# Divisions ahead of the next scores in an attention, rows between convolutions in an mLSTM mixer

### Which function is being tuned?

```python
# first block, per layer; 8 heads of 64, 256 tokens (layer 0: also 256 context tokens)
s_loc = where(col_valid, einsum('brqhd,brkchd->bhrqkc', q, k_blk) * scale + bias, NEG_INF)
s_ctx = einsum('brqhd,bkhd->bhrqk', q, kc) * scale
p = softmax(concatenate([s_loc, s_ctx], axis=-1))
o = p_loc @ v_blk + p_ctx @ vc

# third block's mixer; 8 heads
qk = silu(causal_depthwise_conv(xn @ w_in[:, :2 * QK_WIDTH], conv_w, conv_b))
ig, lf = gates[..., :8] + ig_bias, log_sigmoid(gates[..., 8:] + fg_bias)
dmat = where(causal, b[t] - b[s] + ig[s], -inf)        # b = cumsum(lf)
w = exp(dmat - max(dmat))
h = (w * (q @ k.T)) @ v / max(abs(den), exp(-m))
out = (rms(h) * head_gain * sigmoid(o_pre)) @ w_out
```

### What does the change do?

In the attention's steps, VectorE and ScalarE now do the division of an item of the step before ahead of this step's scores, where it stood behind them. The addition of the column mask to the bias table, one instruction for all 8 heads, becomes four, for two heads each: the first before the scores, each other one at the end of the first step of the pair of heads ahead of it. In the mixer, ScalarE copies the gates before it cuts a unit; VectorE makes the rows of heads 0 to 5 between the convolutions and those of heads 6 and 7 in the second slot, and in every slot does the heads' work ahead of the low part instead of behind it. VectorE's `heads_root(1)` goes out of the last slot to behind it. No arithmetic is added or taken away.

```diff
+ROWS_AT = [(0, 1), (2, 3), (4, 5), (), (6, 7)]
 # first block's attention, step(j), on ScalarE and on VectorE
                     for z in range(2):
+                        if 0 <= j - 1 < len(steps):
+                            divide(2 * j - 2 + z)
                         if j < len(steps):
                             scores(2 * j + z)
-                        if 0 <= j - 1 < len(steps):
-                            divide(2 * j - 2 + z)
+                    if j < len(steps) and steps[j][1] == 0 and steps[j][0] < 3:     # VectorE only
+                        masked(steps[j][0] + 1)
 # VectorE, ahead of the attention
+                def masked(hp):
+                    w.wait_ge(*LD["bb"].at(("bb", l)))
+                    b = BB[:, 2 * hp:2 * hp + 2].rearrange("p h i c -> p (h i) c")
+                    e.tensor_tensor(b, b, cs("colmask").unsqueeze(1).to_broadcast([128, 12, 64]), ALU.add).then_inc(
+                        *V.up(("bb", l, hp)))
                     if g == 1:
-                        w.wait_ge(*LD["bb"].at(("bb", l)))
-                        e.tensor_tensor(BB..., BB..., cs("colmask").unsqueeze(1).to_broadcast([128, 48, 64]), ALU.add)...
+                        masked(0)
-                        w.wait_ge(*V.at(("bb", l)))
+                        w.wait_ge(*V.at(("bb", l, h // 2)))
 # mixer, ScalarE
                 vo(0, lambda i: None, by_unit)
-                through()
                 w.wait_ge(*T.at("gates"))
                 e.activation(GS[0:16, :], bk("gates")[0:16, 0:256], ACT.Copy).then_inc(
                     *A.up("gates", ("free", "gates")))
+                through()
 # mixer, VectorE
                     for i, (u, t) in enumerate(order):
+                        slot(i)
                         if t:
                             through()
-                        slot(i)
...
                 def slot(i):
-                    if i < 3:
-                        rows_of(2 + 2 * i)
-                        rows_of(3 + 2 * i)
+                    if i < 2:
+                        for h in ROWS_AT[3 + i]:
+                            rows_of(h)
...
-                    if i == 11:
-                        heads_root(1)
...
                 for j in range(1, 4):
                     for s in range(2):
                         conv(j, s)
-                    through()
+                    if j == 1:
+                        through()
+                    for h in ROWS_AT[j - 1]:
+                        rows_of(h)
+                    if j > 1:
+                        through()
...
-                rows_of(0)
-                rows_of(1)
                 vo(1, lambda i: slot(i), by_unit)
                 vo(2, lambda i: slot(4 + i), by_unit)
                 vo(3, lambda i: slot(8 + i), by_unit)
+                heads_root(1)
                 gated(1)
                 head_parts(1)
```

More of the change, by code:

```diff
@@ L2129, in mixer @@
                     if g == 1:
-                        w.wait_ge(*LD["bb"].at(("bb", l)))
-                        e.tensor_tensor(BB.rearrange("p h i c -> p (h i) c"), BB.rearrange("p h i c -> p (h i) c"),
-                                        cs("colmask").unsqueeze(1).to_broadcast([128, 48, 64]), ALU.add).then_inc(
-                            *V.up(("bb", l)))
+                        masked(0)
                 items, steps = items_of(l), pairs(l)
@@ L2186, in step @@
                     for z in range(2):
+                        if 0 <= j - 1 < len(steps):
+                            divide(2 * j - 2 + z)
                         if j < len(steps):
                             scores(2 * j + z)
-                        if 0 <= j - 1 < len(steps):
-                            divide(2 * j - 2 + z)
+                    if j < len(steps) and steps[j][1] == 0 and steps[j][0] < 3:
+                        masked(steps[j][0] + 1)
                     if 0 <= j - 3 < len(steps):
```

### What did one profiled run look like?

How to read it: one execution, slowest core, us unless ns; L and a number is a source line. 1 busy time by engine, 2 the same in 40 slices (tenths; PEclk the granted TensorE clock), 3 DMA queues, 4 the chain that set the end, 5 groups by cost and what they waited for, 6 DMA issues and landing times.

```text
span 2542.6 us, 31167 instructions
## 1 busy us (share of the span) xinstructions
PE 2454.9 (97%) x13136; PEld 2079.4 (82%) x13136; DVE 1497.2 (59%) x2144; ACT 1018.7 (40%) x1429; POOL 72.9 (3%) x82
## 2 busy tenths in 40 slices
PE   7999999989999999999999989999999999898998
PEld 4888888858888888888888769977888899776997
DVE  6778495464778496433465655455566545575544
ACT  4222225365312225222225454454555434455443
POOL 0000001200000001000000200000000000000000
PEclk8999999989999999999999989999999999999999
DMA  7556362402555362544352615555534455433554
GB/s 278 189 177 210 119 201 82 137 34 67 166 187 195 121 203 89 163 135 150 118 203 86 145 62 182 183 173 181 182 129 138 145 183 185 150 116 100 183 182 141
DMA packets 239677, 385.83 MB, mean 152 GB/s; under 512 B 8049, under 2 KB 147441, under 8 KB 239473
## 3 DMA queue, kind: packets, MB, share of 16 engines
q1 hardware_dynamic: 236176, 372.43, 44.4%
q0 software_dynamic: 3360, 11.40, 2.1%
HBM read 382.71 MB, written 2.99 MB: 152 GB/s over the span
## 4 chain that ended last, share of the span: by engine, by line
PE 85%; DVE 7%; ACT 4%; DMA 2%; issue 1%; SPq 0%; POOL 0%; DVEq 0%; ACTq 0%
PE ps L522 27%; PE ps L524 26%; PE ps L523 26%; DVE wlo L1819 1%; ACT whi L1203 1%; DVE arena L1843 1%; PE ps L574 1%; PE ps L588 1%; DMA raw<-in_w_mod 1%; PE ps L824 1%; DMA arena<-rpbs 1%; DMA arena<-in_w_mod 1%; DVE small L2154 1%; PE ps L934 0%; ACT arena L1439 0%
## 5 line engine op out<-in xcount | busy, mean ns | idle before, releaser
L1819 DVE TENSOR_TENSOR wlo<-raw,whi 128x2048 fp32r<-128x2048 f32 x279 | 637.1, 2284 | 634.4 <-ACT whi L1203 634.3
L1203 ACT ACTIVATE whi<-raw 128x2048 fp32r<-128x2048 f32 x279 | 532.6, 1909 | 1148.5 <-PE ps L524 860.4
L522 PE MATMUL ps<-wlo,Hhi 128*128 128x512 f32 (+1 forms) x1888 | 710.1, 376 | 23.4 <-DVE Hlo L1972 18.6
L524 PE MATMUL ps<-whi,Hhi 128*128 128x512 f32 (+1 forms) x1888 | 699.7, 371 | 0.0
L523 PE MATMUL ps<-whi,Hlo 128*128 128x512 f32 (+1 forms) x1888 | 699.2, 370 | 0.0
L522 PE MATMUL ps<-Hlo,whi 128*128 128x512 f32 (+1 forms) x1896 | 642.1, 339 | 0.0
L524 PE MATMUL ps<-Hhi,whi 128*128 128x512 f32 (+1 forms) x1896 | 639.7, 337 | 0.0
L523 PE MATMUL ps<-Hhi,wlo 128*128 128x512 f32 (+1 forms) x1896 | 639.0, 337 | 0.0
L522 PEld LDWEIGHTS ps<-wlo,Hhi 128*128 128x128 f32 x1888 | 360.5, 191 | 90.3 <-DVE Hlo L1972 20.6
L524 PEld LDWEIGHTS ps<-whi,Hhi 128*128 128x128 f32 x1888 | 359.9, 191 | 60.3
L523 PEld LDWEIGHTS ps<-whi,Hlo 128*128 128x128 f32 x1888 | 360.6, 191 | 56.7
(11 more groups left out here) (255 smaller groups left out, 1506.1 us busy)
## 6 DMA issues: line engine op xcount, KB each, us to landing
raw<-in_w_ffn_gate_up SPq DMA_DIRECT2D x88, 1024.0 KB, 5.1
raw<-in_w_mod SPq DMA_DIRECT2D x65, 1024.0 KB, 5.1
raw<-in_w_ffn_down SPq DMA_DIRECT2D x44, 1024.0 KB, 4.9
raw<-in_ffn_w_in SPq DMA_DIRECT2D x44, 1024.0 KB, 5.1
raw<-in_attn_w_in SPq DMA_DIRECT2D x36, 1024.0 KB, 5.0
raw<-in_ffn_w_out SPq DMA_DIRECT2D x22, 1024.0 KB, 4.9
raw<-in_w_in SPq DMA_DIRECT2D x16, 1024.0 KB, 5.0
raw<-in_mlstm_w_in SPq DMA_DIRECT2D x12, 1024.0 KB, 5.2
```

Source lines behind the costliest of these rows:

```text
L522: e.matmul(o, L[0], R[1], start=start, stop=False)
L524: return e.matmul(o, L[0], R[0], start=False, stop=stop)
L1203: e.activation(hi_of(n), slot(n), ACT.Copy).then_inc(*A.up(("hi", n)))
L1819: e.tensor_tensor(lo_of(n), slot(n), hi_of(n).bitcast(F32), ALU.subtract).then_inc(*V.up(("lo", n)))
```

### How long did it take before?

| | |
|---|---|
| median of 3 executions | 2543.62 us (2543.16 to 2546.34) |
| the profiled execution | 2544.64 us, span 2542.6 us |
| TensorE matmul busy | 2454.9 us (97%) |
| VectorE busy | 1497.2 us (59%) |
| ScalarE busy | 1018.7 us (40%) |
| granted TensorE clock, mean | 0.984 of full speed |
| the chain that ended last | TensorE 85%, VectorE 7%, ScalarE 4% |
| the mask's add on VectorE (L2131) | twice, 3.36 us each |
| the low part of a unit (L1819) | 279 times, mean 2284 ns |

### Faster or slower?

New time over old: 0.990, so faster.

The changed kernel takes 2517.49 us (median of 4 executions, 2516.72 to 2517.85), against 2543.39 us of the kernel before in the same series (2542.78 to 2546.34): 25.9 us less, ratio 0.990 with a 95% interval of 0.9888 to 0.9912. The forecast was 15 us less, 2529 us: the way was right, and the time lies inside the range given, near its low end.

The account below looks back on a forecast made before the run. TensorE, busy for 97% of the span, was taken as the bound, with gains only at its standstills or lower clock after them. The terms 4 + 4 + 5 + 2 - 1 + 1 = 15 us gave 2529 us, range 2515 to 2540.

Parts of the forecast that it names:

- Attention: First block's two attentions: moving ScalarE's division first saves half of TensorE's waits, 4 us in layer 0 and 4 in layer 1.
- layer 1's start: Start of layer 1's attention: VectorE, busy for 13.21 of 15 us with unchanged work, still sets the chain there.
- The mask's split: First block's attention: splitting the mask's 3.36 us lets scores begin some 2.5 us earlier, gaining perhaps 1 us.
- The rows between the convolutions: Third block's mixer: the first head's rows are there in time, so 5 us of TensorE's 5.5 us wait go.
- The heads ahead of the low parts: Third block's mixer: heads ahead of low parts shorten the chain to the last product, gaining 1 us.
- The clock: Mixer stretch behind the rows' wait: most of the clock, 0.77 there, comes back without the gap, gaining 2 us.
- Late low parts: Mixer: six heads' rows push the last low part some 6 us back, needed about 11 us later; 1 us charged.
- the way to the other side: Mixer: TensorE waits for late low parts, little gained from attention, 2551 us; slower by over 0.2% had chance 0.05.

### Why was the prediction right in its direction and short in its size?

The main cause of the outcome: in three places an engine's program had put an instruction that TensorE was waiting for behind other work that was not yet ready or not yet needed, and the change turned the order round. Measured one by one, the divisions ahead of the next scores and exponential, on both engines, gave 10.3 us (ratio 0.9959), the mixer's rows between convolutions together with the heads' work ahead of the low parts 13.0 us (0.9949), and the gates' copy ahead of a high part 3.3 us (0.9987). Together that is 26.6 us, against 25.9 us for the whole; each figure has an interval of 2 to 4 us to either side.

- **Attention, 8 us forecast: right in its cause and near in size, about 10 us measured.** The forecast took half of TensorE's waits for ScalarE's division (7.0 and 9.2 us). With the divisions alone moved the kernel took 2531.53 instead of 2541.86 us. With only VectorE's order turned it took 2544.1 against 2541.77 us, no gain, so the gain needs ScalarE's division in its new place, as forecast; ScalarE's order alone was not tried. The forecast also had layer 1's start stay with VectorE's chain. That fits: over layer 1 ScalarE's exponentials waited for VectorE's maxima for 8.3 us before and 8.6 us after. Of TensorE's 16.2 us of waiting for ScalarE's division in both layers, 5.8 us went with the whole change, and all its standstill in them fell by 4.4 us; the other 4.9 us of the 9.3 us by which the two became shorter are a higher clock, for which the forecast had no term here. That 8 us came so near is in part luck.
- **The mask's split, perhaps 1 us within that sum: not seen.** The stretch with both attentions shortened by 9.8 us without it and by 10.0 us with it. The forecast had scores begin some 2.5 us earlier. In layer 0 the mask's add was done 0.71 us before TensorE's first scores were there, so it held up nothing; in layer 1 it waited for its table's transfer, 2.95 us before and 4.59 us after. A gain below a microsecond could hide in the spread.
- **The rows between the convolutions, 5 us: right in size, but with a condition that was missed.** TensorE stood for 5.5 us ahead of the first decay matmul and no longer does. But with the rows alone moved the kernel took 2540.59 against 2541.86 us, a ratio of 0.9997: the rows of heads 6 and 7 stayed behind a low part ahead of which VectorE idled for 3.32 us, and TensorE waited there instead. The gain is kept only with the heads' work ahead of the low parts: the two moves together took the kernel to 2529.9 from 2541.77 us.
- **The heads ahead of the low parts, 1 us: the step that was most mis-sized.** The forecast looked for it only in the chain to the last product. It acts in every slot: alone it took the kernel to 2535.85 from 2541.86 us, 5.3 us by the ratio (0.9979), because the heads' small work no longer stands behind a low part that itself waits for ScalarE (25.1 us of such idle time on VectorE in 2215:2335 before, in 9 waits; 7.7 us in 4 waits in the same work with the heads alone moved), and TensorE's waits for the turned scores (3.5 us) are gone. The stretch from the first to the last turned scores fell from 34.7 to 28.8 us.
- **The gates' copy: left out of the sum.** The diff had it and the waits had it (TensorE 3.4 us behind L1732), but the forecast did not price it. Alone it took the kernel to 2537.98 from 2541.86 us, 3.3 us by the ratio; with the rest, some 2 us of it come back as a new wait of TensorE for a head's exponential (2.1 us).
- **The clock, 2 us: undersized, by how much is open.** Over the mixer's three stretches the same products took 80.7 instead of 87.1 us, 6.4 us, as the clock went from 0.91, 0.92 and 0.95 to 1.00. The forecast read it from one stretch of 15 us only. But in another trace of an unchanged mixer, with waits as long, they took 83.3 us, which would leave 2.6 us.
- **Late low parts, 1 us charged; as the way to the other side, 2551 us: did not happen.** The forecast had the last low part between the convolutions pushed back by some 6 us; it began 35.0 us behind the gates' transposes, where it was 27.4 us before, 7.6 us later. Yet no wait of TensorE for a low part is in the trace of the kernel after, where the kernel before had one of 0.9 us. That the three units held in parts covered the delay is the likely reason; no run varied their number.

The Trainium skill, "PSUM — Partial Sum Buffer", section "Engine vs sequencer instructions", says that the queues of ScalarE and VectorE are strictly first in, first out. By that rule, an instruction behind a waiting one waits as well, and the trace agrees: the gates' copy started only when the high part ahead of it had waited 4.35 us for its weights, and with the order turned it ran 3.9 us ahead of it, while the high part's weights were still on their way.

### What carries over to other kernels?

When one engine's program carries both a bulk stream (here the rounding of weights) and small work that another engine waits for, put the small work ahead of the bulk item wherever buffers give the bulk item slack; look at the idle time ahead of the bulk instruction, not only at its duration, since all that stands behind it inherits that idle time. Read every wait of the bottleneck engine in the stretch and price each one that the diff touches, small moves too. And price an order change with its neighbours: the rows made earlier were worth nothing that could be told alone (0.8 us), and some 6 to 7 us more than that beside the heads' work ahead of the low parts, because alone the wait was only passed on to later rows in the same queue.

### What did the runs show of the hardware that was not expected?

Standing still costs TensorE clock as well, and waits of the same length do not cost the same each time. Directly behind its wait of 5.48 us for the rows, two decay matmuls took 0.77 us, and later, behind a wait of 0.18 us, two of the same took 0.46 us (kernel before, timeline of PE):

```profile
2247.88 0.77 PE L1050 MATMUL ps<-arena,cst 128*128 128x128 f32 x2 [5.48 <-DVE arena L2368]
2261.36 0.46 PE L1050 MATMUL ps<-arena,cst 128*128 128x128 f32 x2 [0.18 <-DVE arena L2368]
```

The window directly behind the long wait has a granted clock of 0.50 (columns as in the windows above):

```profile
2247.80:2252.00 4.20, 4.12 (x16) 3.88 (x17) 3.81 (x17) 0.00 (x0) 0.00 (x0) 0.50 0.74 246
```

The clock has two levels, 1.2 and 2.4 GHz, so that window ran at the lower one, and a granted mean of 0.91 over 31 us is a mixture of both. The Trainium skill, "TensorE: Matmul & The Clock Gate", section "Part 1: The HAM clock gate", says that the gate passes half of the pulses or all of them, by how busy TensorE has been; the 0.50 and the 1.00 of these windows agree.

Over the mixer 7.1 us of standstill taken away went with 6.4 us of clock, and the 3.4 us wait for the gates, which lies just ahead of these stretches, belongs to that price too: the clock was 0.52 in 2219:2222 behind it. But in the kernel with the divisions alone moved, with the same waits in its mixer (3.3, 5.7 and 3.5 us), the stretch behind the gates' wait had a clock of 0.99 where it was 0.91, and the three stretches together were 3.6 us shorter. Short waits differ in the same way: with the rows alone moved the clock fell to 0.50 in 2260.3:2266.5, behind a wait of 2.14 us that had ended at 2259.7; with the whole change a wait of 2.07 us at the head's scores left it at 1.00. What a wait costs in clock can thus be read behind each wait of a trace, but one trace does not give it for the next execution.
